# Gate tables stored by column blocks, and a new order for the early heads, picks and one-hots of a product-key expert layer

### What is the reference?

```python
def block(xb):                                   # 128 tokens, run for 4 blocks
    q = (xb @ w_query).reshape(128, 8, 2, 128)
    s = einsum('thpk,hpnk->thpn', q, sub_keys)
    sv, si = top_k(s, 16)                        # 16 of 128 keys, in each half
    cand = sv[:, :, 0, :, None] + sv[:, :, 1, None, :]
    cidx = si[:, :, 0, :, None] * 128 + si[:, :, 1, None, :]
    fv, fpos = top_k(cand.reshape(128, 8, 256), 16)
    eidx = take_along_axis(cidx.reshape(128, 8, 256), fpos, axis=-1)
    g = softmax(fv, axis=-1)
    u = u_tab[eidx]                              # 16384 experts, rows of 1024
    act = gelu(einsum('td,thkd->thk', xb, u))
    return einsum('thk,thkd->td', g * act, v_tab[eidx])
```

### What does the change do?

- Gate tables lie in DRAM by column blocks: a store now writes 16 pieces of 128 columns for each partition, and a load reads whole rows of 2048 elements.
- There are 20 beats for 24, and 32 early picks for 56: one in each of beats 0 to 11, two in 12 to 15, three in 16 to 19.
- The dense heads come in another order (t = 2 done at beat 11, t = 3 at beat 15); two later heads of the picks are taken early instead of four, and the others in the dense stage.
- One-hots and tables run in beats 12 to 19, eight tables a beat; the first one-hots have six buffers instead of two, and each dense tile its own copy of turned picks.
- Each dense tile has one exponential over its 8 heads, and its sums, reciprocals and products in one instruction each.
- The rest of the picks are spread at 1.78 a chunk instead of 1.73.

```diff
-NBEAT = 24
+NAONE = 6
+NBEAT = 20
 def first_pick(b):
-    return 2 * b if b < 16 else 32 + 3 * (b - 16)
+    return b if b < 12 else 12 + 2 * (b - 12) if b < 16 else 20 + 3 * (b - 16)
-GATHER_JOB_AT = {4: 1, 11: 2, 18: 3, 22: 4}
+BEAT_JOB = [(2, 0), (2, 1), (3, 0), (2, 2), (2, 3), (3, 1), (2, 4), (2, 5), (3, 2), (3, 3), (2, 6), (2, 7),
+            (3, 4), (3, 5), (3, 6), (3, 7)]
+GATHER_JOB_AT = {11: 1, 16: 2}
...
+def values_after(b):
+    return 10 + (5 * b + 1) // 2
+QBEAT = 9
+DOT_PAIRS = {11: 1, 12: 2, 13: 2, 14: 1, 15: 1, 16: 1, 17: 1, 19: 3}
+TABLE_BEAT = 12
+def beat_tables(b):
+    return range(8 * (b - TABLE_BEAT), 8 * (b - TABLE_BEAT) + 8) if b >= TABLE_BEAT else range(0)
...
 def pick_at(chunk):
-    return NEARLY + (max(0, chunk) * 173) // 100
+    return NEARLY + (max(0, chunk) * 178) // 100
...
-        aone = area(84, 2, 4, P)
-        bone = area(88, 2, 8, P)
+        aone = area(84, NAONE, 4, P)
+        bone = area(106, 2, 8, P)
...
             def load_gates(blk):
-                sp.dma_start(gstage[blk % 2].rearrange("p (a c) -> p a c", a=16),
-                             gates_in_dram[:, :, blk * P:(blk + 1) * P].rearrange("a p c -> p a c")).then_inc(g_loaded[blk % 2], 16)
+                sp.dma_start(gstage[blk % 2], gates_in_dram[blk]).then_inc(g_loaded[blk % 2], 16)
...
+            def dense_gate_exps(td):
+                act.wait_ge(pk_mx, JOB[2 + td, PH - 1] + 1)
+                act.activation(gate[:, 2 + td, :], gate[:, 2 + td, :], ACT.Exp).then_inc(gates_ex, 1)
...
             def copy_picks(td):
                 act.wait_ge(picks_pe, td + 1)
-                if td == 1:
-                    act.wait_ge(g_pe, 32)
-                act.activation(over[:, 0:3 * P], bank(3, 3 * P), ACT.Copy)
...
+                act.activation(over[:, 3 * P * td:3 * P * (td + 1)], bank(3, 3 * P), ACT.Copy).then_inc(picks_ev, 1)
...
             def copy_gate_table(g):
...
-                    act.dma_start(gates_in_dram[tg], gstage[tg % 2]).then_inc(g_stored[tg % 2], 16)
+                    act.dma_start(gates_in_dram[:, :, tg * P:(tg + 1) * P].rearrange("b p c -> p b c"),
+                                  gstage[tg % 2].rearrange("p (b c) -> p b c", b=16)).then_inc(g_stored[tg % 2], 16)
...
+            def dense_gates(td):
+                q = slice(NGT * PH + PH * td, NGT * PH + PH * td + PH)
+                g = gate[:, 2 + td, :].rearrange("p (h e) -> p h e", h=PH)
+                dve.wait_ge(gates_ex, td + 1)
+                own(dve.tensor_reduce(gsum[:, 0, q], g, AXX, ALU.add))
+                own(dve.reciprocal(gsum[:, 1, q], gsum[:, 0, q]))
+                dve.tensor_tensor(g, g, gsum[:, 1, q].unsqueeze(2).to_broadcast([P, PH, PK]), ALU.mult).then_inc(picks_ok, 1)
...
             def first_one_hots(g):
-                if g >= 2:
-                    dve.wait_ge(g_pe, g - 1)
+                if g % 32 == 0:
+                    dve.wait_ge(picks_ev, g // 32 + 1)
+                if g >= NAONE:
+                    dve.wait_ge(g_pe, g + 1 - NAONE)
...
             for b in range(NBEAT):
                 if b < 16:
-                    k = JOB[2 + b // 8, b % 8]
-                    job(k, gated)
-                    gated = k
...
+                    job(JOB[BEAT_JOB[b]])
+                if b == 0:
+                    pick_gates(0)
+                for n in beat_picks(b):
                     dot(n)
                 if b in GATHER_JOB_AT:
                     hd = GATHER_JOB_AT[b]
...
+                    job(JOB[hd // PH, hd % PH])
+                if b in (11, 15):
+                    dense_gates(b // 15)
+                if b in (12, 17):
+                    pick_gates(1 + b // 17)
+                for g in beat_tables(b):
+                    if g % 2 == 0:
+                        second_one_hots(g // 2)
+                    first_one_hots(g)
```

More of the change, by code:

```diff
@@ L71, with query_beats @@
     if _b < 16:
-        JOBS.append((2 + _b // 8, _b % 8))
+        JOBS.append(BEAT_JOB[_b])
     if _b in GATHER_JOB_AT:
         JOBS.append((GATHER_JOB_AT[_b] // PH, GATHER_JOB_AT[_b] % PH))
-for _hd in range(5, NGT * PH):
+for _hd in range(3, NGT * PH):
     JOBS.append((_hd // PH, _hd % PH))
 JOB = {_j: _k for _k, _j in enumerate(JOBS)}
+def values_after(b):
+    return 10 + (5 * b + 1) // 2
+def query_beats(i):
+    return [b for b in range(NBEAT) if values_after(b) == i]
+QBEAT = 9
+DOT_PAIRS = {11: 1, 12: 2, 13: 2, 14: 1, 15: 1, 16: 1, 17: 1, 19: 3}
+DOT_PAIR0, _seen = {}, 0
+for _b in range(NBEAT + 1):
+    DOT_PAIR0[_b] = _seen
+    _seen += DOT_PAIRS.get(_b, 0)
+TABLE_BEAT = 12
+def beat_tables(b):
+    return range(8 * (b - TABLE_BEAT), 8 * (b - TABLE_BEAT) + 8) if b >= TABLE_BEAT else range(0)
 QUERIES = []
@@ L89 @@
 for _n in range(NPICK):
-    if _n == 14:
+    if _n == 12:
         _order = [3, 4, 5] + _order
-    if _n == 36:
+    if _n == 26:
         _order = [6] + _order
@@ L322, in build @@
         over = cst[:, CCOL["mask"]:CCOL["iota"]]
-        pick_i, pick_j, pick_g, minus_i, minus_g = (over[:, tile(q)] for q in range(5))
-        away = over[:, 5 * P:9 * P].rearrange("p (q n) -> p q n", q=4)
+        picked = [[over[:, tile(3 * td + q)] for q in range(3)] for td in range(2)]
         g2row = sq
@@ L1269, in build @@
         picks_ok, picks_pe, picks_ev = sem("dense_picks"), sem("dense_picks_turned"), sem("dense_picks_copied")
-        a_act, a_dve, b_ok = sem("first_one_hots_act"), sem("first_one_hots_dve"), sem("second_one_hots")
+        a_ok, b_ok, gates_ex = sem("first_one_hots"), sem("second_one_hots"), sem("dense_gate_exps")
         g_pe, g_ev = sem("gate_tables"), sem("gate_tables_copied")
@@ L1336, in _ @@
                     load_gates(c // 8 + 2)
-                if c == 80:
+                if c == 100:
                     sp.wait_ge(fin_ok, 1)
@@ L1569, in _ @@
                     ins.then_inc(g2_pe, 1)
-                if i >= 13 and i % 4 == 1:
-                    values(beat_picks((i - 9) // 4 - 1))
+                for b in query_beats(i):
+                    values(beat_picks(b))
             key_scores(15)
@@ L1592, in gate_tables @@
             def gate_tables(g):
[L1594 to L1597, removed]
+                pe.wait_ge(a_ok, g + 1)
                 pe.wait_ge(b_ok, g // 2 + 1)
@@ L1601, in gate_tables, with beat_dots @@
                 for q in range(4):
-                    ins = pe.matmul(PS[:, 4 + g % 2, tile(q)], aone[:, g % 2, q, :], bone[:, (g // 2) % 2, 4 * (g % 2) + q, :],
+                    ins = pe.matmul(PS[:, 4 + g % 2, tile(q)], aone[:, g % NAONE, q, :], bone[:, (g // 2) % 2, 4 * (g % 2) + q, :],
                                     start=True, stop=True)
                 ins.then_inc(g_pe, 1)
[L1606 to L1616, removed]
+            def beat_dots(b):
+                for m in range(DOT_PAIR0[b], DOT_PAIR0[b + 1]):
+                    dense_dots(2 * m)
+                    dense_dots(2 * m + 1)
+            for b in range(QBEAT, NBEAT):
+                if b > QBEAT:
+                    values(beat_picks(b - 1))
+                if b < NBEAT - 1:
+                    beat_dots(b)
+                if b in (12, 16):
+                    turn_picks(b // 16)
+                for g in beat_tables(b):
+                    gate_tables(g)
+            beat_dots(NBEAT - 1)
             values(beat_picks(NBEAT - 1))
@@ L1630, in _ @@
                 ins.then_inc(d_done, 1)
-                if c in (4, 70):
+                if c in (4, 80):
                     if c == 4:
@@ L1636, in _ @@
                     for half in range(2):
-                        ins = turn(xT, c // 70, half, 6 + half)
+                        ins = turn(xT, c // 80, half, 6 + half)
                     ins.then_inc(x_turned, 1)
@@ L1762, in _, with gate_exps @@
                      ready=lambda c: act.wait_ge(evac, EV0["out2"] + 8 + c + 1))
-            def gate_exps(k):
-                t, h = JOBS[k]
+            def gate_exps(hd):
+                t, h = hd // PH, hd % PH
                 s16 = slice(PK * h, PK * h + PK)
-                act.wait_ge(pk_mx, k + 1)
-                act.activation(gate[:, t, s16], gate[:, t, s16], ACT.Exp, accum_out=gsum[:, 0, k:k + 1]).then_inc(pk_ex, 1)
+                act.wait_ge(pk_mx, JOB[t, h] + 1)
+                act.activation(gate[:, t, s16], gate[:, t, s16], ACT.Exp, accum_out=gsum[:, 0, hd:hd + 1]).then_inc(pk_ex, 1)
+            def dense_gate_exps(td):
+                act.wait_ge(pk_mx, JOB[2 + td, PH - 1] + 1)
+                act.activation(gate[:, 2 + td, :], gate[:, 2 + td, :], ACT.Exp).then_inc(gates_ex, 1)
             def copy_scores(m):
@@ L1845, in dense_gelu @@
                 act.activation(weight_pair(m), bank(m % 2).rearrange("p (c n) -> p c n", c=2), ACT.Gelu).then_inc(s_ev, 1)
[L1847 to L1850, removed]
+            copied = 0
             for b in range(NBEAT):
-                for i in range(6 + 4 * b, min(10 + 4 * b, len(QUERIES))):
-                    copy_query(i)
```

(81 more changed lines are left out.)

### What does the profiler show before the change?

The page is one execution under the profiler, slowest core; times in us unless marked ns, Lnnn a source line. Parts: engine busy times, 40 slices in busy tenths (PEclk is TensorE's granted clock), DMA queues, the critical chain, the costliest instruction groups (busy, mean ns, idle before and its releaser), DMA issues.

```text
span 2775.0 us, 24927 instructions
## 1 busy us (share of the span) xinstructions
PE 2532.4 (91%) x8876; PEld 1459.4 (53%) x8876; DVE 1487.6 (54%) x3441; ACT 652.0 (23%) x1559; POOL 314.1 (11%) x287
## 2 busy tenths in 40 slices
PE   6999999999999999998998877668999999989877
PEld 3454555444444444454586665445666666656533
DVE  5444454220033433236456878856777676766675
ACT  2022364010000012224233445421111112111120
POOL 0000000000000000000001001212222222222230
PEclk9999999999999999999999999889999999999989
DMA  9621021112156411110244656779999999999995
GB/s 368 236 92 61 31 71 51 61 61 91 60 227 227 151 61 61 67 55 31 94 172 148 242 187 229 306 265 354 405 387 388 388 389 400 395 400 379 369 370 208
DMA packets 120742, 592.33 MB, mean 213 GB/s; under 512 B 10000, under 2 KB 42768, under 8 KB 76592
## 3 DMA queue, kind: packets, MB, share of 16 engines
q0 software_dynamic: 40656, 321.93, 29.4%
q1 hardware_dynamic: 76944, 247.48, 24.4%
q10 hardware_dynamic: 3024, 21.40, 1.9%
HBM read 571.90 MB, written 18.87 MB: 213 GB/s over the span
## 4 chain that ended last, share of the span: by engine, by line
PE 73%; DMA 14%; DVE 10%; issue 1%; ACT 1%; SPq 1%; POOL 0%; DVEq 0%; ACTq 0%; POOLq 0%
PE PS L609 24%; PE PS L1579 12%; PE PS L1628 11%; DMA arena<-in_u_turned 9%; PE PS L639 8%; PE PS L1151 4%; PE PS L1197 3%; PE PS L794 2%; DMA arena<-in_peer_uv 1%; PE PS L1602 1%; PE PS L814 1%; PE PS L803 1%; DMA arena<-in_ada 1%; DVE arena L2221 1%; PE PS L1172 1%
## 5 line engine op out<-in xcount | busy, mean ns | idle before, releaser
L1579 PE MATMUL PS<-hT,arena 128*128 128x256 f32 x2048 | 488.4, 395 | 60.4 <-DMA arena<-in_u_turned 60.4
L1579 PEld LDWEIGHTS PS<-hT,arena 128*128 128x128 f32 x2048 | 406.5, 199 | 171.6 <-DMA arena<-in_u_turned 71.1
L609 PE MATMUL PS<-arena,ring 128*128 128x512 f32 x832 | 359.2, 593 | 2.1 <-issue 0.8
L609 PE MATMUL PS<-hT,ring 128*128 128x256 f32 (+1 forms) x928 | 303.2, 486 | 7.0 <-ACT arena L1779 4.1
L2342 POOL DMA_INDIRECT arena<-in_peer_uv,arena x151 | 176.2, 1167 | 1158.3 <-DVE arena L2153 465.7
L609 PEld LDWEIGHTS PS<-arena,ring 128*128 128x128 f32 x832 | 157.0, 190 | 203.2 <-issue 201.9
L609 PEld LDWEIGHTS PS<-hT,ring 128*128 128x128 f32 x928 | 179.4, 196 | 124.7 <-issue 103.5
L2182 DVE CUSTOM_DVE_ANT_0 arena<-arena 128x1024 f32<-128x1024 f32 x151 | 183.9, 1222 | 97.5 <-DMA arena<-in_peer_uv,arena 95.5
L639 PE MATMUL PS<-hT,ring 128*128 128x512 f32 x512 | 221.9, 596 | 1.7 <-ACT hT L429 1.7
L1628 PE MATMUL PS<-arena,hT 128*128 128x512 f32 x384 | 173.6, 598 | 14.1 <-DVE hT L2231 14.1
L2199 DVE SCALAR_TENSOR_TENSOR arena<-arena 128x1024 f32<-128x1024 f32 x114 | 146.1, 1281 | 42.8 <-ACT arena L1796 42.5
(11 more groups left out here) (349 smaller groups left out, 2893.6 us busy)
## 6 DMA issues: line engine op xcount, KB each, us to landing
ring<-in_wstream SPq DMA_DIRECT2D x45, 2048.0 KB, 7.9
arena<-in_u_turned SPq DMA_DIRECT2D x128, 512.0 KB, 9.0
arena<-in_peer_uv SPq DMA_DIRECT2D x128, 512.0 KB, 9.2
arena<-in_ada POOLq DMA_DIRECT2D x24, 2048.0 KB, 9.4
gate_tables<-arena ACTq DMA_DIRECT2D x16, 1024.0 KB, 5.8
arena<-gate_tables SPq DMA_DIRECT2D x16, 1024.0 KB, 22.7
arena<-in_peer_uv,arena POOLq DMA_INDIRECT x151, 9.4
xT<-in_xT POOLq DMA_DIRECT2D x1, 2048.0 KB, 18.6
```

Source lines behind the costliest of these rows:

```text
L609: ins = pe.matmul(o, l, r, start=(a == 0), stop=(a == len(lhs) - 1))
L1579: ins = pe.matmul(dense_bank(j), ubuf[j % 3][:, tile(k)], hT[:, k, 256:512], start=(k == 0), stop=(k == KD - 1))
```

### How long did it take before?

| what | before |
|---|---|
| time, median of 3 runs (lowest to highest) | 2775.61 us (2775.04 to 2776.07) |
| the profiled execution: time | 2776.91 us |
| its span | 2775.0 us |
| TensorE busy | 2532.4 us (91%) |
| VectorE busy | 1487.6 us (54%) |
| ScalarE busy | 652.0 us (23%) |
| DMA | 592.33 MB, mean 213 GB/s |
| store of one gate table block, issue to landing, median of 16 | 5.8 us |
| load of one gate table block, issue to landing, median of 16 | 22.7 us |

### What happened to the run time?

Change in run time: -3.8%.

| what | after |
|---|---|
| time, median of 4 runs (lowest to highest) | 2670.11 us (2668.25 to 2673.24) |
| ratio to the kernel before, 95% interval | 0.9615 (0.9597 to 0.9633) |
| the profiled execution: time | 2670.24 us |
| its span | 2668.4 us |
| TensorE busy | 2472.2 us (93%) |

I part the time at the issue of the first gate load, which comes when all 64 tables are stored: 1839.4 us before and 1742.1 us after. The early stage so ended 97 us sooner, and what follows it took 928.1 us of the profiled execution for 937.5.

A forecast was written before the change was run, and what follows sets the result against it. VectorE was taken to lead the early stage and full DMA engines to bound the dense one; -65 us early and +15 us dense made -50 us, about 2725 us, range 2680 to 2775 us.

The forecast's parts named there:

- VectorE's own work in the early stage: Early stage: 24 picks fewer about 31 us, two heads about 18, single exponentials and batched gates some 8; 57 us less.
- the waits in the early stage: Early stage: part of 28.5 us of one-hot waits and of 29.8 us of dots' waits for rows return; 8 us.
- the single exponentials: Early stage, VectorE: single exponentials, together with batched gates, save some 8 us.
- The layout: Dense stage: contiguous gate loads keep the stream at 405 instead of 384 GB/s, about 5% of 800 us, some 43 us.
- The 24 picks taken back by the dense stage: Dense stage: 24 picks come back at 1.03 MB each, 25 MB, costing 61 us at 405 GB/s.
- that idle tail: End of the dense stage: picks reach almost to the last chunk, into a tail with idle DMA; no separate size given.
- The six one-hot buffers: Early stage: six buffers should return part of the 28.5 us that the one-hots wait.
- The feared way to a slower kernel: Early stage: scattered stores hold staging buffers, 16 waits of some 5 us, no early gain; 2790 us; slower given 0.15.

### Why was the prediction too small?

**The main cause.** About half of the 106 us comes from the layout of the gate tables in DRAM, and most of the other half from the exponentials of the dense heads leaving a chain between ScalarE, TensorE, the gathers and VectorE in the early stage, that is, up to the issue of the first gate load. The new layout alone, in the kernel before, took 2723.20 us beside 2777.82; taken out of the changed kernel alone, it cost 54 us (2724.52 for 2670.11). One exponential for each head, put back into the changed kernel alone, cost 49 us (2719.39 us). The new layout with 32 early picks, and nothing else of the change, took 2712.70 us: the moved picks are worth about 10 us beyond the layout, and the rest of the change 42 us. Since the changed kernel with single exponentials (2719.39 us) was no faster than that, the new order, the buffers and the batched sums together gain nothing without the exponentials out of the chain.

**VectorE's own work in the early stage** was forecast at 57 us less: 24 picks, two heads, and 8 us for the exponentials and batched gates. Its busy time there fell by 52 us. This step held.

**The step that failed: the waits in the early stage, and in them the exponentials.** The forecast priced the single exponentials by the instructions that VectorE saves, with the batched gates 8 us, and gave 8 us to all waits. VectorE's idle time fell by 46 us. Its waits for gathered rows alone fell from 59.4 to 23.8 us, and fewer picks do not suffice for that. With one exponential for each head put back in front of the picks' weights, the tables were done 46 us later, and VectorE waited 63.7 us for rows, with the same 32 early picks. In a beat two table loads of 1.28 us and the exponential stood between the scores' copy and the pick's weight; TensorE waited 4.49 us instead of 1.54, and its next four matmuls ran at the lower of its two clock levels (granted 0.50, that is 1.2 GHz, against 1.00) and took 3.78 us instead of 1.98; so the row came free late and the next one landed late. With the same exponentials and as many loads moved to where ScalarE waits for the queries anyway, the kernel took 2674.66 us, as fast as with the batched ones. So here neither the loads' time on ScalarE nor the number of exponentials matters, only that they stand in the chain. In the kernel before with the new layout and 32 early picks, but its own order of exponentials, the waits for rows are gone, and VectorE itself waits 46.8 us for the exponentials. Taking the exponentials alone out of the loop in the old order was not run, so how much of the last 42 us would have come without the new order of the heads stays open.

The Trainium skill, on its page "ScalarE: Activation LUTs", section "What ACT_TABLE_LOAD costs", gives 1283 ns for a load and a drain of 1380 ns with it. The traces agree on the 1283 ns; in one beat with single exponentials the load starts 0.01 us after the end of the copy in front of it, and the exponential 1.30 us after the start of the load, so no drain is seen there.

**The layout** was forecast to give 43 us, from a rate of 405 instead of 384 GB/s. The mechanism was right and the size too small: the part behind the tables lost 61 us when the layout alone was changed, and grew by 57 us when it alone was taken back. The 405 GB/s taken for the rate of most slices was reached by only 13 of the 40 slices of the kernel before; in the changed kernel, with gate loads in whole rows, 31 of 40 run at 414 to 419 GB/s. In the packet records of the kernel before a piece of 512 bytes took 28 ns (median) and, with whole rows, one of 8192 bytes 312 ns, so 1.4 times as long for each byte. Of the 57 us that the old layout cost in the new schedule, these pieces took 22 us of all 16 DMA engines, the other packets, slower beside them, 16 us, and idle time of the engines 19 us; what the engines waited for in that last part was not followed.

The Trainium skill, on its page "DMA: Bandwidth & Descriptors", in the section "Specifications", names 512 bytes as the least transfer for line rate. Here 16 MB of loads in pieces of exactly 512 bytes took 62 us of all 16 engines, with the old layout put back into the changed kernel, and 40 us in pieces of 8192 bytes, without it, so the measurement differs from the page and decides.

**The 24 picks taken back by the dense stage** were forecast at 61 us. With the layout already changed they added 53 us there. For 25 MB that would be 470 GB/s, more than any slice shows, so part of them fell into time that the DMA engines had left idle; with the layout alone the last 120 us had run at 312 GB/s and a DMA share of 0.80. The forecast named that idle tail, but its sum took only 3 us off for it. Together with the layout the stage behind the tables became 9 us shorter, where the sum had it 15 us longer: this is the second term that was mis-sized.

**The six one-hot buffers** were forecast to return part of 28.5 us. With two of them the changed kernel took 2677.45 us, no clear difference: the waits of before did not come back with the two buffers.

**The feared way to a slower kernel**, stores in 512-byte pieces that hold the staging buffers, did not come in the changed kernel: a store landed in 5.7 us for 5.8 before, and 3.9 with the old layout in the new schedule. In the old schedule it did come, and small: with the layout alone a store took 8.7 us, ScalarE waited 15.0 us for staging buffers, and the tables were done 6.5 us later.

So the direction was right, and the sum of -50 us was about half of what came: 32 us were missed in the early stage (97 for 65) and 24 behind it.

### What carries over to other kernels?

Price a change of ScalarE's function by where it stands: here, where another engine waited for the instruction behind the table load, the load, that engine's wait and its lower clock added up to 49 us, and where ScalarE waited itself, as many loads cost nothing that shows. Put small pieces on the side of a DRAM round trip that has DMA to spare, and check that the stores' buffers come free in time. Take the full rate of a DMA-bound stage from slices well away from the disturbance, since its neighbours can be disturbed too.

### What was not expected of the hardware?

- With ScalarE's single exponentials in front of the picks' weights TensorE waited up to 4.5 us in a beat, and its mean granted clock stood at 0.80 to 0.84 over 150 us, for 0.97 to 1.00 in the changed kernel.
- Stores to DRAM in pieces of 512 bytes, 1 MB each, landed in 5.7 us (median of 16) in the early stage of the changed kernel, where the DMA share was 0.55, and in 8.7 us in the old schedule; loads in such pieces landed in 23.8 us in the dense stage, and whole rows there in 16.8.
